# Folded Fourier features, and two mixers projected before the others, in a one-core two-block model

**Profile.** One profiled execution on the slowest core, in us unless ns is written; L12 is line 12 of the kernel. 1 busy time (PEld: TensorE's weight loads), 2 busy tenths in 40 slices (PEclk: granted clock), 3 DMA queues, 4 the chain that ended last, 5 costly groups with the idle time before them and its releaser, 6 DMA issues.

```text
span 1913.8 us, 25914 instructions
## 1 busy us (share of the span) xinstructions
PE 1890.4 (99%) x10992; PEld 1655.0 (86%) x10992; DVE 1466.3 (77%) x1175; ACT 1157.6 (60%) x943; POOL 23.0 (1%) x19
## 2 busy tenths in 40 slices
PE   9999999999999999999999999999999999999998
PEld 7989998899997998998888888888888888888886
DVE  5485877756765777643889889889898898988986
ACT  4374554545443355443777767777777777777775
POOL 0011000000000000000000000000000000000000
PEclk9999999999999999999999999999999999999999
DMA  8533565555553465552699999999999999999994
GB/s 310 177 111 111 184 219 186 180 186 185 167 181 115 153 198 184 189 178 66 218 363 375 367 330 362 375 369 358 348 347 372 375 358 345 345 370 373 353 382 164
DMA packets 257642, 503.82 MB, mean 263 GB/s; under 512 B 7744, under 2 KB 97984, under 8 KB 257520
## 3 DMA queue, kind: packets, MB, share of 16 engines
q1 hardware_dynamic: 256880, 499.41, 73.6%
q0 software_dynamic: 496, 2.56, 0.4%
q10 hardware_dynamic: 144, 0.12, 0.0%
HBM read 501.01 MB, written 1.05 MB: 262 GB/s over the span
## 4 chain that ended last, share of the span: by engine, by line
PE 91%; DVE 4%; ACT 3%; issue 2%; DMA 0%; SPq 0%; ACTq 0%; DVEq 0%
PE ps L965 10%; PE ps L967 10%; PE ps L966 10%; PE ps L449 8%; PE ps L451 8%; PE ps L450 8%; PE ps L492 7%; PE ps L986 5%; PE ps L988 5%; PE ps L987 5%; PE ps L494 3%; ACT w_hi L1109 2%; DVE w_lo L1552 2%; PE ps L975 1%; PE ps L509 1%
## 5 line engine op out<-in xcount | busy, mean ns | idle before, releaser
L1552 DVE TENSOR_TENSOR w_lo<-raw,w_hi 128x2048 fp32r<-128x2048 f32 x474 | 1085.0, 2294 | 324.0 <-ACT w_hi L1109 322.7
L1109 ACT ACTIVATE w_hi<-raw 128x2048 fp32r<-128x2048 f32 x474 | 907.2, 1916 | 532.1 <-PE ps L451 196.4
L965 PE MATMUL ps<-w_hi,xg_hi 128*128 128x512 f32 x896 | 353.9, 395 | 1.8 <-DVE w_lo L1552 1.7
L967 PE MATMUL ps<-w_hi,xg_lo 128*128 128x512 f32 x896 | 349.4, 390 | 0.0
L966 PE MATMUL ps<-w_lo,xg_hi 128*128 128x512 f32 x896 | 349.0, 390 | 0.0
L449 PE MATMUL ps<-ht,w_hi 128*128 128x256 f32 x768 | 220.0, 287 | 0.0
L451 PE MATMUL ps<-ht,w_lo 128*128 128x256 f32 x768 | 218.0, 284 | 0.0
L450 PE MATMUL ps<-ht,w_hi 128*128 128x256 f32 x768 | 218.0, 284 | 0.0
L492 PE MATMUL ps<-ht,w_hi 128*128 128x512 f32 x576 | 203.9, 399 | 0.1
L965 PEld LDWEIGHTS ps<-w_hi,xg_hi 128*128 128x128 f32 x896 | 168.3, 188 | 38.5 <-issue 5.2
L967 PEld LDWEIGHTS ps<-w_hi,xg_lo 128*128 128x128 f32 x896 | 168.2, 188 | 35.9
(11 more groups left out here) (358 smaller groups left out, 2434.8 us busy)
## 6 DMA issues: line engine op xcount, KB each, us to landing
raw<-in_moe_w_gate SPq DMA_DIRECT2D x112, 1024.0 KB, 6.5
raw<-in_moe_w_up SPq DMA_DIRECT2D x112, 1024.0 KB, 6.3
raw<-in_moe_w_down SPq DMA_DIRECT2D x112, 1024.0 KB, 6.2
raw<-in_w_in SPq DMA_DIRECT2D x28, 1024.0 KB, 5.4
raw<-in_ret_w_in SPq DMA_DIRECT2D x24, 1024.0 KB, 4.9
raw<-in_w_gate_up SPq DMA_DIRECT2D x22, 1024.0 KB, 4.9
raw<-in_w_down SPq DMA_DIRECT2D x11, 1024.0 KB, 4.8
raw<-in_dense_w_gate SPq DMA_DIRECT2D x11, 1024.0 KB, 5.1
```

The costliest lines, as they stand in the source:

```text
L965: pe.matmul(k.ps[:, bank, :], x_hi[:, i, own], hi[:, c, :], start=i == 0, stop=False)
L967: mm = pe.matmul(k.ps[:, bank, :], x_lo[:, i, own], hi[:, c, :], start=False, stop=i == KD - 1)
L1109: act.activation(k.hi_slab(n), k.raw_slab(n), ACT.Copy).then_inc(k.sem["split_hi"], 1)
L1552: dve.tensor_tensor(k.lo_slab(n), k.raw_slab(n), k.hi_slab(n).bitcast(F32), ALU.subtract).then_inc(k.sem["split_lo"], 1)
```

**Timings so far.**

| | us |
|---|---|
| median of 3 runs (1911.08 to 1919.66) | 1915.24 |
| profiled execution, its own time | 1915.13 |
| span of that execution in the trace | 1913.8 |
| TensorE matmuls busy | 1890.4 |
| VectorE busy | 1466.3 |
| ScalarE busy | 1157.6 |
| GpSimd busy | 23.0 |

**Computes.**

```python
def fourier_mixer(h, w_out):
    b, s, d = h.shape
    hg = h.astype(jnp.float32).reshape(b, s, FNET_GROUPS, FNET_GROUP_DIM)   # 4 groups of 256 features
    y = jnp.fft.fft2(hg, axes=(1, 3), norm='ortho').real
    return y.reshape(b, s, d).astype(h.dtype) @ w_out
```

**Modification.** For the feature transform the 256 features of a group are folded into 128 sums and 128 differences. The sums give the even frequencies, the differences the odd ones; the rows of the output weights are loaded in that order. GpSimd folds three groups, VectorE the fourth. The norm's squares are added up between the residual sums, as one other layer already did. In the first block the two attentions' slabs come first (3, 4, 5, 9, 10, 11, then 0, 1, 2, 6, 7, 8), the four step columns are multiplied inside the slab at place 3, and the scores, the turning of values and the step sums stand between projections; the last six projections share two banks, and ScalarE's and VectorE's work is reordered to match.

```diff
+PROJECT_ORDER = (3, 4, 5, 9, 10, 11, 0, 1, 2, 6, 7, 8)
-INTERLEAVED = (FFN1,)
+INTERLEAVED = (MIX1, FFN1)
+    by_parity = fnet_w.rearrange("(g p two) n -> p g two n", p=P, two=2)
+    out += [by_parity[:, g, :, :] for g in range(KD // 2)]
+def fold(k, engine, g):
+    engine.wait_ge(k.sem["h_whole"], 4 * WHOLE[MIX1] + g + 1)
+    low, high = k.h32[:, 2 * g, :], k.h32[:, 2 * g + 1, :]
+    engine.tensor_tensor(k.folded[:, 2 * g, :], low, high, ALU.add)
+    return engine.tensor_tensor(k.folded[:, 2 * g + 1, :], low, high, ALU.subtract)
@@ pool_program
+    for g in range(3):
+        fold(k, pool, g).then_inc(sem["pool_made"], 1)
@@ tensor_features, per feature chunk
+            if with_steps:
+                step = pe.matmul(k.ps[:, 6, c * NH:(c + 1) * NH], k.xt[:, i, c * P:(c + 1) * P], k.param("w_dt", i * NH, NH),
+                                 start=i == 0, stop=i == KD - 1)
 def u_bank(j):
-    return (j + 4) % 6
+    return (4, 5, 0, 1, 2, 3, 4, 3, 4, 3, 4, 3)[j]
@@ tensor_start
-            for t in range(TT):
-                for i in range(KD):
-                    mm = pe.matmul(ps[:, 6, t * NH:(t + 1) * NH], k.xt[:, i, t * P:(t + 1) * P],
-                                   k.param("w_dt", i * NH, NH), start=i == 0, stop=i == KD - 1)
+        if j > 5:
+            last_in_bank = max(i for i in range(j) if u_bank(i) == u_bank(j))
+            pe.wait_ge(sem["u_copied"], last_in_bank + 1)
+        if j == 5:
+            pe.wait_ge(sem["u_copied"], 5)
+            tensor_sb_scores(k, pe)
+        if j == 6:
+            pe.wait_ge(sem["step_logits"], 1)
+            tensor_turn(k, pe, 6, 10).then_inc(sem["values_turned"], 1)
+        if j == 7:
...
+            tensor_turn(k, pe, 7, 22).then_inc(sem["values_turned"], 1)
+            tensor_step_sums(k, pe)
+        if j == 9:
+            pe.wait_ge(sem["before_ready"], 1)
+            pe.wait_ge(sem["values_copied"], 2)
+            tensor_moba_scores(k, pe)
@@ tensor_fourier
-        if g == 3:
-            tensor_norm_rows(k, pe, MIX1, 7, k.sq[:, 0, :])
+        if g < 3:
+            pe.wait_ge(sem["pool_made"], GATES_EARLY + g + 1)
         for t in range(TT):
             b = 2 * g + t
+            if b == 6:
+                tensor_norm_rows(k, pe, MIX1, 7, k.sq[:, 0, :])
             if b == 7:
                 pe.wait_ge(sem["root_ready"], 3)
             for c in range(2):
-                mm = pe.matmul(ps[:, b, :], k.h32[:, 2 * g + c, t * P:(t + 1) * P], cos_sin[:, c, :],
-                               start=c == 0, stop=c == 1)
+                mm = pe.matmul(ps[:, b, c * S:(c + 1) * S], k.folded[:, 2 * g + c, t * P:(t + 1) * P], over_features[:, c, :],
+                               start=True, stop=True)
@@ vector_sum, between the residual sums
+                if n == 3 and norm == MIX1:
+                    fold(k, dve, 3)
                 last = vector_add_square(k, dve, n, SQUARED[norm])
```

More of the change, by code:

```diff
@@ L90, in host_constants @@
     w = 2 * np.pi * ((np.arange(S)[:, None] * np.arange(S)[None, :]) % S) / S
-    cs = np.concatenate([np.cos(w), np.sin(w)], 1).reshape(2, P, 2 * S).transpose(1, 0, 2).reshape(P, -1) / 16
-    ns = (-np.sin(w)).reshape(2, P, S).transpose(1, 0, 2).reshape(P, -1) / 16
-    three = np.concatenate([cs, ns], 1).astype(f)
+    over_tokens = [a.reshape(2, P, S).transpose(1, 0, 2).reshape(P, -1) / 16 for a in (np.cos(w), -np.sin(w))]
+    over_features = [a[:P, parity::2] / 16 for parity in range(2) for a in (np.cos(w), np.sin(w))]
+    three = np.concatenate(over_tokens + over_features, 1).astype(f)
     return lasting, np.stack([one, two, three])
@@ L370, in weight_slabs @@
 def weight_slabs(w_in, w_branch, w_o, w_gate_up, w_down, ret_w_in, ret_w_out, dense_gate, dense_up, dense_down, fnet_w):
-    out = [columns_of(w_in, j * BW + (COL_D - COL_DT if j >= 9 else 0)) for j in range(12)]
+    out = [columns_of(w_in, j * BW + (COL_D - COL_DT if j >= 9 else 0)) for j in PROJECT_ORDER]
     branch_rows = w_branch.rearrange("a b (k p) n -> p (a b k) n", p=P)
@@ L392, in weight_slabs @@
     out += [rows_of(dense_down, 2 * i) for i in range(FF_ROWS)]
-    out += [rows_of(fnet_w, 2 * i) for i in range(KD // 2)]
+    by_parity = fnet_w.rearrange("(g p two) n -> p g two n", p=P, two=2)
+    out += [by_parity[:, g, :, :] for g in range(KD // 2)]
     assert len(out) == MOE
@@ L467, in clear_banks, with tensor_features @@
                   k.zero[:, :].unsqueeze(1).to_broadcast([P, 4, P]), start=True, stop=True)
-def tensor_features(k, pe, bank):
+def tensor_features(k, pe, bank, with_steps=False):
     hi, lo = tensor_slab(k, pe)
@@ L478, in tensor_features @@
                                  k.ht_hi[:, i, :], k.ht_lo[:, i, :], i == 0, i == KD - 1)
+            if with_steps:
+                step = pe.matmul(k.ps[:, 6, c * NH:(c + 1) * NH], k.xt[:, i, c * P:(c + 1) * P], k.param("w_dt", i * NH, NH),
+                                 start=i == 0, stop=i == KD - 1)
+    if with_steps:
+        step.then_inc(k.sem["steps_projected"], 1)
     mm.then_inc(k.sem["slab_used"], 1)
@@ L561, in tensor_start @@
     for j in range(12):
-        if j >= NRAW:
-            pe.wait_ge(sem["u_copied"], j - NRAW + 1)
+        if j == 3:
+            pe.wait_ge(sem["w_dt_scaled"], 1)
+            pe.wait_ge(sem["x_copied"], 4)
+        if j > 5:
+            last_in_bank = max(i for i in range(j) if u_bank(i) == u_bank(j))
+            pe.wait_ge(sem["u_copied"], last_in_bank + 1)
         if j == 0:
@@ L566, in tensor_start @@
         else:
-            tensor_features(k, pe, u_bank(j))
+            tensor_features(k, pe, u_bank(j), j == 3)
         if j == 2:
@@ new lines, in tensor_start @@
+        if j == 6:
+            pe.wait_ge(sem["step_logits"], 1)
+            tensor_turn(k, pe, 6, 10).then_inc(sem["values_turned"], 1)
+        if j == 7:
+            pe.wait_ge(sem["features_root"], 1)
+            pe.wait_ge(sem["rows_root"], 1)
+            pe.wait_ge(sem["u_copied"], 6)
+            tensor_turn(k, pe, 7, 22).then_inc(sem["values_turned"], 1)
[4 more added lines that the diff above has]
+            tensor_moba_scores(k, pe)
@@ new lines, in tensor_step_sums, with tensor_sb_scores @@
+def tensor_step_sums(k, pe):
+    sem, ps, step = k.sem, k.ps, k.small[:, 32:40]
+    pe.wait_ge(sem["steps_ready"], 1)
+    pe.matmul(ps[:, 5, 0:4], k.const("prefix"), step[:, 0:4], start=True, stop=True)
+    pe.matmul(ps[:, 5, 4:8], k.const("ones"), step[:, 0:4], start=True, stop=False)
+    pe.matmul(ps[:, 5, 4:8], k.const("prefix"), step[:, 4:8], start=False, stop=True).then_inc(sem["steps_summed"], 1)
+def tensor_sb_scores(k, pe):
+    u, order = k.u, k.tensor_order
+    for h in (0, 2, 1, 3):
+        if h == 1:
+            order.wait(order.done(mm))
+        r = slice(h % 2 * HD, h % 2 * HD + HD)
+        q, key = u[r, 6 + h // 2, :], u[r, 8 + h // 2, :]
+        pe.matmul(wide(banks(k, 0), h), key[:, 0:P], q, start=True, stop=True)
+        mm = pe.matmul(tail(banks(k, 0), h), key[:, P:S], q[:, P:S], start=True, stop=True)
+    mm.then_inc(k.sem["sb_scored"], 1)
@@ L580, in tensor_turn, with tensor_moba_scores @@
+def tensor_moba_scores(k, pe):
+    u, order = k.u, k.tensor_order
+    for h in (0, 2, 1, 3):
+        if h == 1:
+            order.wait(order.done(mm))
+        r = slice(h % 2 * HD, h % 2 * HD + HD)
+        q, key = u[r, 18 + h // 2, :], u[r, 20 + h // 2, :]
+        pe.matmul(tail(banks(k, 5), h), q[:, 0:P], key[:, 0:P], start=True, stop=True)
+        mm = pe.matmul(wide(banks(k, 5), h), q[:, P:S], key, start=True, stop=True)
+    mm.then_inc(k.sem["moba_scored"], 1)
 def tensor_turn(k, pe, bank, chunks):
@@ L605, in tensor_gate @@
     else:
-        pe.wait_ge(k.sem["values_copied"], n + 1)
+        pe.wait_ge(k.sem["moba_top"], 1)
     tensor_features(k, pe, 6 + n % 2)
@@ L630, in tensor_mixers @@
 def tensor_mixers(k, pe):
[L632 to L660, removed]
+    sem, ps, u = k.sem, k.ps, k.u
     pe.wait_ge(sem["sb_softplus"], 1)
@@ L667, in tensor_mixers @@
     mm.then_inc(sem["sb_summed"], 1)
-    tensor_gate(k, pe, 2)
-    tensor_gate(k, pe, 3)
+    tensor_gate(k, pe, 0)
+    tensor_gate(k, pe, 1)
     pe.wait_ge(sem["moba_weights"], 1)
+    pe.wait_ge(sem["u_copied"], 12)
     for h in range(NH):
@@ L677, in tensor_mixers @@
     mm.then_inc(sem["moba_turned"], 1)
+    tensor_gate(k, pe, 2)
     pe.wait_ge(sem["sb_weights"], 1)
     tensor_weighted(k, pe, 0, k.zb, k.vb).then_inc(sem["sb_mixed"], 1)
-    tensor_gate(k, pe, 4)
+    tensor_gate(k, pe, 3)
     pe.wait_ge(sem["moba_copied"], 1)
     tensor_weighted(k, pe, 3, k.pd, k.vd).then_inc(sem["moba_mixed"], 1)
+    tensor_gate(k, pe, 4)
     pe.wait_ge(sem["ssm_steps"], 1)
@@ L689, in tensor_mixers @@
     mm.then_inc(sem["ssm_running"], 1)
+    tensor_gate(k, pe, 5)
     pe.wait_ge(sem["xbc_silu"], 1)
@@ L864, in tensor_fourier @@
     sem, ps = k.sem, k.ps
-    cos_sin = k.stage[:, 0:4 * S].rearrange("p (c n) -> p c n", c=2)
```

(182 more changed lines are left out.)

28 lines of the change are left out of this document (9 added, 19 removed).

**After the run.** The edit saved 0.84% of the run time.

| | before | after |
|---|---|---|
| median of 5 runs, us | 1917.73 (1911.08 to 1919.66) | 1899.45 (1897.7 to 1901.93) |
| ratio, 95% interval | | 0.9916 (0.9899 to 0.9934) |
| span of the profiled execution, us | 1913.8 | 1898.1 |
| mean granted clock of the profiled execution | 0.994 | 0.996 |

The kernel became faster by 0.84%, 16 us by the ratio of 0.9916. The quotient of the two medians is 0.9905, 18.3 us, which lies inside the ratio's interval; what follows goes by the ratio. The two profiled executions differ by 15.7 us. The granted clock is the share of full speed at which TensorE was allowed to run.

The account below looks back on a forecast made before the run. TensorE was taken to bound both changed places, busy for 1890.4 of 1913.8 us. The terms, 6.1 + 3.5 + 1.5 + 1.0 - 0.5 = 11.6 us, took 1915.2 to 1903.6 us, range 1897 to 1910.

Parts of the forecast that it names:

- The feature transform halves: Fourier layer: half the columns remain in the feature transform, so half of its 13.84 us, 6.9 us, is saved.
- 0.8 us of new waiting on folds, squares and root: Fourier layer: squares, row norm and root are covered only by the last two banks, costing about 0.8 us.
- 3.5 us of the mixers' waits: First block: of three waits totalling 4.6 us and smaller ones, some 3.5 us go, covered by projections.
- 0.5 us of new waits on banks: First block's projections: banks now reused after two projections cost 0.5 us of new waits.
- the step products do not slow the clock: First block: 32 four-column products, spread between wide ones, no longer slow the matmuls after them, giving back about 1.5 us.
- another slow stretch: First block: a slow stretch after the 2.3 us wait may give another 1 us.
- The strongest way to the other side: Fourier layer and projections: slowed GpSimd folds hold the transform, tight banks stall projections, the saving is eaten: about 1917 us.
- Later stages shift and do not stretch: Stages after the changed places: fed by TensorE's own pace, they were expected to shift without becoming longer.

Follow-up runs that it names:

- the mixers' part: Kernel before with only the new order of projections, step products inside a slab and small products between projections: 1904.39 us, ratio 0.9948.
- the Fourier part alone: Kernel before with only the fold, halved feature transform, output weights' rows by parity and squares between the sums: 1910.04 us, ratio 0.9973.

**Why the prediction was right in direction and range, and too small.**

The forecast was 11.6 us less, 1903.6 us, in a range of 1897 to 1910; the kernel took 1899.45 us, 16 us less by the ratio of 0.9916. **The main cause** is the mixers' part: put alone on the kernel before it gave 10.0 us (ratio 0.9948, interval 0.9933 to 0.9963). It holds two things of like size. One is TensorE's clock, which falls to half rate for microseconds at a time: with the old order of work kept, the step products spread between wide ones and matmuls of zeros put into the four waits, the time fell by 5.7 us (0.997, 0.9957 to 0.9983), while the mean granted clock rose from 0.992 of full speed to 0.996. The other is the waits: in two executions at full clock, the first block took 454.9 us with the waits filled and 449.8 us with them gone, 5.1 us. Together that is 10.8 us, inside the 7.1 to 12.8 us of the interval. The rest of the change is the halved feature transform: alone it gave 5.2 us (0.9973, 0.9961 to 0.9985).

Point by point:

- *The feature transform halves, 6.9 us, and TensorE's pace sets the end.* Right: 13.84 us became 7.01 in the trace, and the timed 5.2 us (2.9 to 7.5) holds the 6.8.
- *0.8 us of new waiting on folds, squares and root.* It did not come: the pieces run through the norm sums without an idle gap. The folds were done ahead of TensorE, 0.73 to 1.18 us for each instruction.
- *3.5 us of the mixers' waits go, 0.5 us of new waits on banks.* Undersized. Waits of 2.3, 1.2, 1.1 and 0.8 us all went, and no projection waited for a bank. What the forecast did not name is the wait for the merge of the gates with the mixers' outputs, which grew from 0.7 to 2.4 us, since TensorE arrives 9.1 us earlier and the merge, behind ScalarE's table load and sigmoid, starts only 7.4 us earlier. Net 5.1 us instead of 3.0.
- *Spread between wide products, the step products do not slow the clock: 1.5 us, and perhaps 1 us at another slow stretch.* This is the step that was mis-sized. The mechanism is shown: with the products put back as one run in the kernel after, TensorE ran at half clock for 6.82 us from 2.9 us into the run on, and in the traces of eight kernels the stretch stands in the four that have the run and in none of the four that spread it. But the size was read from one execution. The profiled execution of before lost 3.4 us to half rate in the first block and had a mean clock of 0.994; 17 timed ones had 0.992 in the mean, and the difference, 0.002 of 1914 us, is 3.8 us more than that trace showed. An estimate of the time lost to the clock, (1 - clock) x span, is 15.3 us in the mean of those 17 runs and 8.0 us in that of 5 runs after, 7.3 us less, where the forecast had 2.5.
- And the step was thought to stand by itself, which it does not: the step products moved alone gave 0.9992 (0.9979 to 1.0006), and in nine of its 12 runs the mean clock, 0.990 to 0.993, was no higher than before; in the one of them that was profiled the clock fell at the mixers' scores, for 17.06 us. The gain came when the four waits were filled too, or gone.
- *The strongest way to the other side, slow folds and tight banks at 1917 us:* it did not happen. The folds did slow, from 0.73 to 1.18 us for two of the six instructions on GpSimd, but they were ready 0.8 to 1.0 us before TensorE needed them, and no projection waited for a bank.
- *Later stages shift and do not stretch.* Right: from the clearing of banks behind the Fourier layer to the end it is 1913.8 - 884.8 = 1029.0 us before and 1898.1 - 868.8 = 1029.3 after, although the DMA engines are busy for nearly all of it.

Left open: the slower pace of the feed-forward's matmuls in the one profiled execution of before (about 1.7 us of the 10.0 between the two traces), and what decides in which execution the clock falls at the scores. Nor is the changed kernel free of such stretches for certain: the one execution with the products put back as a run lost another 3.41 us at half rate behind the wait for the merge.

**What to carry to other kernels.**

Where TensorE alternates between long products and short dependent ones, put the short ones between long ones whose data are ready, and look at the clock of several executions before sizing the gain: one trace shows one draw of several. To tell a wait from the clock that it lowers, fill the wait with matmuls of zeros; what that gives is the clock's part, and what shortening the wait gives on top is the wait's own. And when an engine arrives earlier, look at the next place where it meets the others: here 1.7 us were given back at a merge behind a table load.

**What the runs showed of the hardware.**

- The clock of TensorE can fall without an idle gap: in the kernel after with the step products as one run, the engine was busy for all of the 7.30 us ahead of 6.82 us at half rate, for the last 2.9 us (34.44 to 37.30) with four-column pieces. The Trainium skill, "TensorE: Matmul & The Clock Gate", "Why this matters for your kernels", warns of idle gaps between bursts; this run adds busy runs of narrow pieces to them.
- A stretch of half clock can be long although the engine is busy: with the step products alone moved into the slab it was 17 us (0.50 from 91.83 to 108.89), with TensorE busy for 16.95 us of it. It began during score products, 1.3 us behind an idle wait of 1.1 us. The kernel before and the one with the Fourier part alone ran through the same place at full clock in their profiled executions.
- A four-column float32 product hides nothing behind a wide one: 0.12 us for its two pieces and 0.10 us in the piece that follows, 3.5 us for 16, exactly what the run of 32 pieces took (3.47 us).
